# A decoder block on one core: fp32r projections, grouped attention with stationary values, two overflow blocks inside the expert loop

**Profiler page.** One profiled execution on the slowest core, in us unless ns is written; L12 is line 12 of the kernel. 1 busy time (PEld: TensorE's weight loads), 2 busy tenths in 40 slices (PEclk: granted clock), 3 DMA queues, 4 the chain that ended last, 5 costly groups with the idle time before them and its releaser, 6 DMA issues. The chain is left out here.

```text
span 2205.2 us, 31188 instructions
## 1 busy us (share of the span) xinstructions
PE 1923.6 (87%) x9394; PEld 1451.3 (66%) x9394; DVE 1217.7 (55%) x2128; ACT 1003.6 (46%) x1429; POOL 322.8 (15%) x629
## 2 busy tenths in 40 slices
PE   1599999999999999999999999649999999999760
PEld 0367967867887687976666544338777777777540
DVE  4723432414453154556565423358888888888535
ACT  2223523424554255642221122227777777777524
POOL 0200000101121021210000001112222222222004
PEclk9999999998989989899999999769999999999875
DMA  8110110510000000035555441239999999999716
GB/s 279 29 49 20 48 29 19 190 29 11 2 10 1 1 11 10 20 96 143 144 143 146 125 180 57 77 142 353 398 399 399 398 399 399 399 399 377 286 60 235
DMA packets 236320, 358.89 MB, mean 163 GB/s; under 512 B 27201, under 2 KB 125513, under 8 KB 236113
## 3 DMA queue, kind: packets, MB, share of 16 engines
q1 hardware_dynamic: 222802, 308.18, 40.5%
q0 software_dynamic: 7200, 26.22, 3.2%
q10 hardware_dynamic: 6240, 23.60, 2.7%
HBM read 323.33 MB, written 34.64 MB: 162 GB/s over the span
## 5 line engine op out<-in xcount | busy, mean ns | idle before, releaser
L2071 DVE TENSOR_TENSOR w_lo<-room,w_hi 128x2048 fp32r<-128x2048 f32 x102 | 233.1, 2287 | 47.1 <-ACT w_hi L1969 47.1
L1969 ACT ACTIVATE w_hi<-room 128x2048 fp32r<-128x2048 f32 x102 | 194.9, 1913 | 23.5 <-DMA room<-in_w_exp_down_dram 18.7
L2071 DVE TENSOR_TENSOR w_lo<-wup,w_hi 128x2048 fp32r<-128x2048 f32 x68 | 155.5, 2292 | 56.6 <-ACT w_hi L1969 56.6
L1969 ACT ACTIVATE w_hi<-wup 128x2048 fp32r<-128x2048 f32 x68 | 129.9, 1916 | 98.8 <-DMA wup<-in_w_exp_up_dram 75.5
L668 ACT ACTIVATE nsa_X<-nsa_X,nsa_low 128x64 f32<-128x64 f32 (+4 forms) x192 | 115.9, 604 | 70.2 <-DVE nsa_low L695 68.2
L695 DVE CUSTOM_DVE_ANT_0 nsa_X<-nsa_S,room 128x64 f32<-128x64 f32 (+4 forms) x192 | 104.8, 546 | 72.6 <-PE nsa_S L596 48.7
L1885 PE MATMUL GP<-w_hi,xT_hi 128*128 128x512 f32 x272 | 112.9, 415 | 33.1 <-DVE xT_lo L2064 33.1
L619 PE MATMUL nsa_O<-nsa_v,nsa_PT 128*128 128x64 f32 x1056 | 139.6, 279 | 0.0
L619 PEld LDWEIGHTS nsa_O<-nsa_v,nsa_PT 128*128 128x128 f32 x1056 | 137.2, 203 | 2.0 <-issue 0.8
L1916 PE MATMUL YP<-w_hi,aT_hi 128*128 128x512 f32 x272 | 112.1, 412 | 17.2 <-DVE aT_lo L2082 17.2
L1389 PE MATMUL oM<-w_out_sb,mt 128*128 128x512 f32 x256 | 113.3, 602 | 2.5 <-DMA w_out_sb<-in_w_out_dram 1.8
(11 more groups left out here) (352 smaller groups left out, 4231.9 us busy)
## 6 DMA issues: line engine op xcount, KB each, us to landing
wup<-in_w_exp_up_dram SPq DMA_DIRECT2D x34, 2048.0 KB, 10.6
room<-in_w_exp_down_dram SPq DMA_DIRECT2D x34, 2048.0 KB, 11.2
wgate<-in_w_exp_gate_dram SPq DMA_DIRECT2D x17, 2048.0 KB, 11.6
room<-in_w_exp_gate_dram SPq DMA_DIRECT2D x17, 2048.0 KB, 11.6
expert_rows<-mod_ffn ACTq DMA_DIRECT2D x34, 512.0 KB, 6.2
mg_wada<-in_w_ada_dram SPq DMA_DIRECT2D x32, 512.0 KB, 3.8
mix_wq<-in_w_in_dram SPq DMA_DIRECT2D x16, 512.0 KB, 4.0
expert_rows<-room SPq DMA_DIRECT2D x16, 512.0 KB, 7.2
```

Source lines behind the costliest of these rows:

```text
L1969: act.activation(w_hi[n][:, part], raw[:, part], ACT.Copy).then_inc(hi_done, 1)
L2071: dve.tensor_tensor(w_lo[n][:, part], raw[:, part], w_hi[n][:, part].bitcast(F32), ALU.subtract).then_inc(lo_done, 1)
```

**Timings so far.**

| what | us |
|---|---|
| median of 3 runs | 2234.2 (2227.68 to 2237.55) |
| the profiled execution's own time | 2206.98 |
| its span | 2205.2 |
| PE busy | 1923.6 (87%) |
| DVE busy | 1217.7 (55%) |
| ACT busy | 1003.6 (46%) |
| POOL busy | 322.8 (15%) |
| FoX, first projection to last output | 134 to 476 of the span |
| NSA | 476 to 965 |
| experts | 1487 to 2150 |

**Reference program.**

```python
h = rmsnorm(x, g_pre_mix) * (1 + sc_m) + sh_m          # 1024 tokens x 1024
q_a, kv_a, gl_a, qkv_b, f_b, mg = split(h @ w_in)
# NSA: 8 heads in 2 key/value groups; per query tile of 128: compressed (63 keys),
# selected and window (640 keys) softmax attention, gated and added
y_a = nsa_attention(q_a, kcmp, vcmp, kslc, vslc, kwin, vwin, sigmoid(gl_a), ...)
# FoX: 8 heads, causal softmax attention with cumulative log-forget bias
y_b = forgetting_attention(q_b, k_b, v_b, f_b + b_forget)
ga, gb = split(sigmoid(mg))
mixed = (ga * (y_a @ w_o_nsa) + gb * (y_b @ w_o_fox)) @ w_out
x = x + gt_m * rmsnorm(mixed, g_post_mix)
h2 = rmsnorm(x, g_pre_ffn) * (1 + sc_f) + sh_f
# 32 experts (1024 -> 512 -> 1024, SwiGLU), top 2 of the best group, blocks of 128 tokens
y = hierarchical_moe(h2, ...)
out = x + gt_f * rmsnorm(y, g_post_ffn)
```

**Change tried.** Projections: `h` is kept as two fp32r parts (`h_hi`, `h_lo`, split in the norm stage by ACT and DVE), and each 128-column weight tile is split in the same way. The values are projected as the other tiles are, staged and transposed. Attention goes by groups of two query tiles: the probabilities are scaled by POOL ahead of the transposes, every transposed chunk is evicted twice (high part by ACT, low part by DVE), and the values (high and low part side by side, 128 columns) are stationary. The compressed branch handles all 8 tiles of a head in one group. ACT and DVE fold the result's two halves into `y`, which goes to DRAM and is loaded again by the merge. The compression weights are loaded for each NSA group. The experts' loop runs 34 blocks, with the last two experts read from the overflow table; the conditional loop takes what is beyond.

```diff
 def project_columns(...)
-            last = pe.matmul(a.S[slot][:, half * 512:(half + 1) * 512], w[:, k, :],
-                             hT[:, k, half * 512:(half + 1) * 512], start=(k == 0), stop=(k == ND - 1))
+            pe.matmul(out, hi[:, k, :], h_hi[:, k, cols], start=(k == 0), stop=False)
+            pe.matmul(out, hi[:, k, :], h_lo[:, k, cols], start=False, stop=False)
+            last = pe.matmul(out, lo[:, k, :], h_hi[:, k, cols], start=False, stop=(k == ND - 1))
...
+def turn_values(pe, g, a, slot):
+    for i in range(NT):
+        last = pe.transpose(a.S[slot][:, i * P:(i + 1) * P], a.X[:, STAGE, i * P:(i + 1) * P], g.ident[:, :])
...
 attend_pe, weigh
-        for b in range(0, u.nk, P):
-            w = min(P, u.nk - b)
-            last = pe.matmul(out, a.PT[n % 2][0:w, b:b + P], v(b // P), start=(b == 0), stop=(b + P >= u.nk))
+        for e, (off, width, b, tile) in enumerate(chunk.entries):
+            out = O[:, 0:2 * P] if tile is None else O[:, tile * P:(tile + 1) * P]
+            ends = closes and e == len(chunk.entries) - 1
+            pe.matmul(out, v(b), a.PTh[chunk.w % PARTS][:, off:off + width], start=(opens and e == 0), stop=False)
+            last = pe.matmul(out, v(b), a.PTl[chunk.w % PARTS][:, off:off + width], start=False, stop=ends)
...
+    def lo(chunk):
+        dve.wait_ge(a.hi_done, c0 + chunk.c + 1)
+        part = [compressed.PTh, compressed.PTl] if chunk.group.compressed else [a.PTh[chunk.w % PARTS], a.PTl[chunk.w % PARTS]]
+        dve.tensor_tensor(part[1][:, 0:chunk.cols], a.T[chunk.c % 2][:, 0:chunk.cols],
+                          part[0][:, 0:chunk.cols].bitcast(F32), ALU.subtract).then_inc(a.lo_done, 1)
...
+    def fold(o):
+        grp = plan.O[o][0]
+        y = a.y[grp.h * HD:(grp.h + 1) * HD, grp.j * 2 * P:(grp.j + 1) * 2 * P]
+        dve.wait_ge(a.fold_begun, o0 + o + 1)
+        dve.tensor_tensor(y, a.O[o % 2][HIGH, 0:2 * P], y, ALU.add).then_inc(a.folded, 1)
...
+    def normalise(grp):
...
+        for u in grp.scores:
+            x = a.X[:, u.n % RING, 0:u.nk]
+            last = pool.tensor_scalar(x, x, a.fac[:, u.n % RING:u.n % RING + 1], None, ALU.mult)
+        last.then_inc(a.normed, 1)
...
 experts
+    N_LOOP = N_EXP + 2
...
+            first, second = (sp.value_load(overflow[0:1, 1 + j:2 + j], min_val=0, max_val=N_EXP - 1) for j in range(2))
+            sp.wait_ge(lo_done, (N_EXP - 2) * 6)
+            w.load_gate(sp, d, first, 0)
...
-            with pe.Fori(0, N_EXP // 2 - 1) as r:
+            with pe.Fori(0, N_LOOP // 2 - 1) as r:
```

More of the change, by code:

```diff
@@ L288, in _, with split @@
             dve.wait_ge(scaled, 2)
+            def split(i, s):
+                for b in range(2):
+                    dve.wait_ge(hi_done, i * 2 + (b + 1))
+                    dve.tensor_tensor(h_lo[:, 4 * b:4 * b + 4, bass.ds(i * P, P)],
+                                      tps[s][b][:, :].rearrange("p (k t) -> p k t", t=P),
+                                      h_hi[:, 4 * b:4 * b + 4, bass.ds(i * P, P)].bitcast(F32), ALU.subtract
+                                      ).then_inc(copied, 1)
             with dve.Fori(0, NT // 4) as r:
@@ L301, in _ @@
                         dve.tensor_tensor(h[s][:, :], h[s][:, :], mod[:, 0:D], ALU.add).then_inc(shifted_d, 1)
+                    if s > 0:
+                        split(i - 1, (s - 1) % 2)
+                    if s == 3:
+                        split(i, s % 2)
         @block.tensor
@@ L353, in _ @@
         def _(sp):
-            w_mix.load_fox(sp, d, 0)
+            for part, x in ((LOW, d["cmp_w1_k"]), (HIGH, d["cmp_w1_v"])):
+                sp.dma_start(w1[part, :, part], x[0].rearrange("l d e -> d l e")).then_inc(w1_loaded, 16)
+            w_mix.load(sp, d, 0, C_QB, w_mix.fox_loaded)
+            w_mix.load(sp, d, 1, C_KB, w_mix.fox_loaded)
             sp.wait_ge(step, 9)
@@ L360, in _ @@
         def _(pool):
+            for part, other in ((LOW, HIGH), (HIGH, LOW)):
+                pool.memset(w1[part, :, other], 0.0).then_inc(w1_cleared, 1)
+            pool.wait_ge(w1_cleared, 2)
             pool.memset(valid[:, :], 1.0).then_inc(made, 1)
@@ L386, in _ @@
             last.then_inc(turned, 1)
-            pe.wait_ge(cmp_step, 3 + LEVELS)
-            pe.matmul(pec_ps[:, :], added[:, 0, :], g.ones[:, 0:1], start=True, stop=True).then_inc(cmp_step, 1)
+            pe.wait_ge(cmp_step, 2)
+            pe.wait_ge(w1_loaded, 32)
+            pe.wait_ge(w1_cleared, 2)
+            for l in range(CMP_LEN):
+                last = pe.matmul(pec_ps[:, :], w1[:, l, :], pe_cols[:, l:l + 1], start=(l == 0), stop=(l == CMP_LEN - 1))
+            last.then_inc(cmp_step, 1)
         @block.scalar
         def _(act):
+            act.wait_ge(loaded, 48)
+            act.activation(w_hi[:, :, :], w[:, :, :], ACT.Copy).then_inc(w_split, 1)
             act.wait_ge(cmp_step, 1)
@@ L407, in _ @@
         def _(dve):
[L410 to L417, removed]
+            dve.wait_ge(w_split, 1)
+            dve.tensor_tensor(w_lo[:, :, :], w[:, :, :], w_hi[:, :, :].bitcast(F32), ALU.subtract).then_inc(w_split, 1)
             dve.wait_ge(loaded, 48)
@@ new lines, in load_halves, with split_hi, split_lo @@
+    def load_halves(self, eng, d, s, low, high, grp, loaded):
+        for half, c in ((LOW, low), (HIGH, high)):
+            eng.dma_start(self.raw[s][:, :, half], d["w_in"][0, :, bass.ds(grp * HD + c, HD)]
+                          .rearrange("(k p) n -> p k n", p=P)).then_inc(loaded[s], 16)
+    def split_hi(self, act, s):
+        return act.activation(self.hi[s][:, :, :], self.raw[s][:, :, :], ACT.Copy)
+    def split_lo(self, dve, s):
+        return dve.tensor_tensor(self.lo[s][:, :, :], self.raw[s][:, :, :], self.hi[s][:, :, :].bitcast(F32),
+                                 ALU.subtract)
@@ L496, in chunks, with __init__ @@
+CR_SCORE = 2
+CR_TURN = 1
+CR_LO = 2
+CR_WEIGH = 4
+CR_FOLD = 2
+CR_NORM = 1
+RING = 6
+PARTS = 4
+class Scores:
+    def __init__(self, h, i, br, k0, nk):
+        self.h, self.i, self.br, self.k0, self.nk = h, i, br, k0, nk
+        self.s = self.n = self.free = None
     @property
@@ L524, with __init__ @@
[L524 to L537, removed]
+class Chunk:
+    def __init__(self, group, entries):
+        self.group, self.entries = group, entries
+        self.cols = sum(width for _, width, _, _ in entries)
+        self.c = self.w = None
@@ new lines, with __init__ @@
+class Group:
+    def __init__(self, h, j, br, scores):
+        self.h, self.j, self.br, self.scores = h, j, br, scores
+        self.compressed = br == "cmp"
+        self.chunks = []
+        if self.compressed:
+            self.chunks.append(Chunk(self, [(0, 512, None, None)]))
+            return
+        first, last = scores
+        blocks = [range(u.k0 // P, (u.k0 + u.nk) // P) for u in scores]
+        both = [(b, None) for b in blocks[0] if b in blocks[1]]
+        one = [(b, tile) for tile in range(2) for b in blocks[tile] if b not in blocks[1 - tile]]
+        entries, off = [], 0
+        for b, tile in both + one:
+            width = 2 * P if tile is None else P
+            if off + width > 512:
+                self.chunks.append(Chunk(self, entries))
+                entries, off = [], 0
+            entries.append((off, width, b, tile))
+            off += width
+        self.chunks.append(Chunk(self, entries))
@@ new lines, with __init__, steps, lead @@
+class Plan:
+    def __init__(self, groups):
+        self.groups = groups
+        self.M = len(groups)
+        self.S, self.N, self.C, self.W, self.O, self.G = 0, 0, [], [], [], 0
+        ends = []
+        for m, grp in enumerate(groups):
+            grp.m = m
+            grp.s0 = self.S
+            for u in grp.scores:
+                u.s = self.S
+                self.S += 1
+                if not grp.compressed:
+                    u.n = self.N
+                    self.N += 1
+            if not grp.compressed:
+                grp.g = self.G
+                self.G += 1
+            for chunk in grp.chunks:
+                chunk.c = len(self.C)
+                self.C.append(chunk)
+                if not grp.compressed:
+                    chunk.w = len(self.W)
+                    self.W.append(chunk)
+            for u in grp.scores:
+                ends.append((u, len(self.C)))
+            if not grp.compressed:
+                last = self.O[-1] if self.O else None
+                if last is None or (last[0].h, last[0].j) != (grp.h, grp.j):
+                    self.O.append([])
+                self.O[-1].append(grp)
+                grp.o = len(self.O) - 1
+        tiles = [(u, end) for u, end in ends if u.n is not None]
+        for u, _ in ends:
+            if u.n is None:
+                before = [end for v, end in ends if v.n is None and v.s < u.s]
+                u.free = before[-1] if before else 0
+            else:
+                u.free = tiles[u.n - RING][1] if u.n >= RING else 0
```

(243 more changed lines are left out.)

850 lines of the change are left out of this document (409 added, 441 removed).

**Outcome.** Run time went up by 9.3%.

| | us | against the kernel before |
|---|---|---|
| before, median of 4 | 2230.94 (2223.26 to 2237.55) | |
| after, median of 4 | 2433.19 (2424.19 to 2440.79) | 1.0935 (1.0884 to 1.0987) |

The kernel became 202 us slower. The profiled executions have spans of 2205.2 and 2439.0 us, 233.8 apart, since the profiled run of before is its quickest (2206.98 us); stage by stage that difference splits as follows, each stage bounded by the first matmul of its kind.

What follows compares the result with a forecast made beforehand. PE was taken to bound the mixers, weight streaming the experts. Projections 70 - 25 + 10, attention 30, experts 55, norm and merge -5: 135 us saved, to 2099; predicted 2098 us, 2040 to 2155 in 8 cases of 10.

Steps and rivals of the forecast that it cites:

- the other side: Mixers' attention: POOL scaling, transposing and splitting serialise, clock falls, NSA pass 100 us, ending about 2265; slower given 0.03.
- PE work in an NSA pass: Attention over an NSA pair: value matmuls serving two tiles cut PE from 75 to about 55 us.
- DVE's 62 us: NSA attention: subtractions 25, bias about 24, compressed branch 6, folds and inverses 6; pass about 73 instead of 78.
- 85 were forecast: FoX and NSA: projections 70 less 25 plus 10, and attention 30 us saved.
- Projections save 70 us: Mixer projections: fp32r matmuls replace plain fp32, a tile 10.9 instead of 14.1 us, over 22 tiles.
- the values' turn: Projections: staging and turning values, a serial ACT, PE, DVE chain at 6 value tiles, gives back about 25 us.
- the overlap in NSA: NSA: overlapping the compression chain returns some 10 us.
- The two overflow blocks: Experts: two blocks alone after the loop, about 90 us, cost 32 in the loop; 55 us saved.
- Norm and merge: Norm's extra split and reloading `y` in the merge cost about 5 us.

**Why the prediction was wrong.**

The prediction was 2098 us, 2040 to 2155, faster; measured were 2433, 202 us slower than before.

**The main cause** is one line of the score computation that the prediction never priced. The correction pass with the low parts of the keys was cut from a contraction over 128 rows to one over 64. Each score tile then switches TensorE from 128 rows to 64 and back; the next weights aren't loaded under the running matmul any more, and a 512-column low pass holds PE for 0.43 instead of 0.23 us at 2.4 GHz. On top of that, the granted clock in NSA went from 0.92 to 0.67, with tens of microseconds at the 1.2 GHz level in which PE's records show no wait for another engine. With the 128 rows put back alone the kernel took 2309.5 us, 124 less. With the 64 rows put into the kernel before alone it took 2651.5 us, 422 more, with a clock of 0.61 in NSA. By the tiling rule in the Trainium skill, "TensorEngine Tiling (Array Packing)", Key Properties (changing the tiling mode drains TensorE), each switch costs a drain; the traces agree, with the 0.2 us above.

**The second cause** is the scaling on POOL ahead of the transposes. The prediction's sum gave POOL no term at all; it stood only in the sentence on the other side. It takes 2.84 us for 128x1024 where DVE's subtraction of the same size takes 1.22; the Trainium skill, "Trainium Architecture — The Big Picture", The five engines, in one table, calls streaming elementwise work on that engine 2 times slower than on DVE; here the scaling against the subtraction is 2.3, and the same addition in the norm of the kernel before 1.9 (2.34 and 1.23 us). In the kernel as changed it is mostly hidden behind the slow PE: with one column scaled instead of all, FoX and NSA together fell by 43 us. With the rows put back it shows: 141 us. With both undone, FoX and NSA took 829.5 us instead of 1098.8, and 861.6 before the change.

Point by point:

- *PE work in an NSA pass falls from 75 to 55 us, DVE's 62 us bind, the pass takes 73 us instead of 78.* This is the step that failed. The first pass took 130.7 us (589.2 to 719.9); in the kernel before it had taken 84.2 (510.1 to 594.3), as the 78 was only a stretch out of a pass. The value matmuls did get cheap as forecast: two matmuls of 256 columns start 0.12 us apart at 2.4 GHz, mostly. But the 55 us assumed score matmuls at their old price and a clock near 0.9. DVE was busy for 59 of the pass's 130.7 us and bound nothing. The size was off as well. With both costs undone the first pass took 78.7 us, with PE busy for 65 of them and DVE for 56: some 5 us less than before, as forecast, but not with PE at 55. FoX had no such gain: its first pair's attention took 42.5 us from the first score matmul to the next projections, where the kernel before took 36.5. FoX and NSA together gained 32 us on before (829.5 and 861.6), where 85 were forecast.
- *Projections save 70 us, the values' turn gives back 25, the overlap in NSA returns 10: 55.* About right. From the first projection to the first score matmul a FoX pair took 39.7 us instead of 45.6 at its start, an NSA group 65.5 instead of 74.5 (the first of each): 24 and 18 us over four pairs and two groups, and some 3 us for the queries of the second pair in each group, 48 in all, an estimate from the first of each kind.
- *The two overflow blocks save 55 us in the loop.* Right in direction, too large. Blocks store their rows every 18.4 us, not every 15.8: I had counted the 6.3 MB of weights and left out about 1 MB of gathered and stored rows, at the same 398 GB/s. In the kernel before, the two blocks after the loop cost 74 us, not 90: the stores of the last loop block and of the last extra one begin at 2074.9 and 2148.8. In the loop two blocks cost 37, which leaves 37 saved (my own 90 less 32 would have been 58, not 55). The experts' stretch fell by 31.4 us.
- *Norm and merge cost about 5.* Too small: 20.7 us up to the first FoX projection alone. The first matmul behind the norm began 9.5 us later (94.98 instead of 85.50), with the splits of `h` ahead of it, and the 32 one-column fp32 matmuls of the compression bias took 13.7 us right ahead of the projections (before, one matmul after a DVE sum that ran beside PE). At the merge's start PE waits 14.4 us for the first weights, where the merge before began 1.7 us behind the last transposes of NSA.
- *The strongest way to the other side: the POOL chain serialises and the clock falls, 2265.* It named a low clock, but from waiting. The clock was low where PE's records show no wait for another engine, and the runs that add or remove the 64-row pass alone moved it from 0.92 to 0.61 and from 0.67 to 0.82.

It is the change of row count that stops the weight loads, not the 64 rows as such. The value product of the compressed branch has two 64-row matmuls in a row, then 128-row ones. PEld in the kernel with both costs undone, at 2.4 GHz:

```profile
941.21 0.18 PEld L761 LDWEIGHTS nsa_O<-cmp_PTh,cmp_v 64*128 64x128 f32 x1 [0.17 <-issue]
941.32 0.19 PEld L761 LDWEIGHTS nsa_O<-cmp_PTl,cmp_v 64*128 64x128 f32 x1
941.64 0.19 PEld L767 LDWEIGHTS nsa_O<-nsa_PTh,nsa_v 128*128 128x128 f32 x1
```

The second 64-row load follows the first by 0.11 us, as between 128-row ones; the load behind the change waits 0.32. How the 422 us split can only be estimated: the line makes 352 low passes of 64 rows, and a switch in and one out at 0.2 us each are 141 us, so well over half went with the lower clock. What stays open is why the clock falls, for the stops or for the half-used rows; no run here has a long stretch of 64-row matmuls without switches.

**What to carry to other kernels.**

Look at the partition count of both operands of each matmul in a diff, not only at its columns: a contraction over 64 rows between ones over 128 saved nothing and cost up to 0.2 us at each switch, and the clock besides. Halving rows to save buffer space or a DVE subtraction is dear on an engine that bounds the stage. And give every engine that a change newly puts into a chain its own line in the sum: POOL's 314 us of scaling were mostly hidden in the first result (43 us) and came out as 141 us once PE was mended. When a leave-out experiment changes the data that a router sees, compare stages, not totals.

**What the runs showed of the hardware that was not expected.**

- PE's records can be without a gap for 20 us (620 to 640) and the clock stays at the 1.2 GHz level through it, in the kernel with 64-row passes between 128-row ones (144 changes of row count in an NSA pass). In the kernel before, with 32 such changes in a pass, the pass began at that level as well (0.50 at 510 to 520 us) and was at 2.4 GHz 20 us later.
- The price of the alternation hardly depends on the columns: 0.20 us more for a low pass of 512 columns (0.43 and 0.23), 0.15 for one of 128 (0.26 and 0.11), 0.20 for a 128-column high pass between two low ones (0.26 and 0.06).
- POOL's `tensor_scalar` with a per-partition factor needs 2.84 us for 128x1024 fp32; its `tensor_tensor` of the same size took 2.34 in the kernel before.
